# Expert stage of a mixture-of-experts layer: groups of 512 FF columns instead of 256, and a tree of width tests

## The diff under test

A group of an expert has 512 FF columns instead of 256 (seven groups instead of fourteen), and twelve units instead of six: four of gate, four of up (each two blocks of 128 rows x 512 columns, 2 KB a row instead of 1 KB), and four of down. Six units of the next expert are rounded and split ahead instead of two. The width 192 is dropped, and the tests form a tree: at most 128 first, then halves of the rest. The dense layer keeps its groups of 256. The wide form for more than 256 tokens alternates two sets of four PSUM banks between gate and up, and runs two groups in a loop body. In the narrow form the wait for the previous expert's output copies comes after the first gate and up, the wait for the split rows asks for this expert's first block only, and the turn of the next block stands between two halves of the last down product.

```diff
-FFN_G, EXP_G = FF // 256, FE // 256
+FFN_G, EXP_G = FF // 256, FE // 512
+EXP_D = 2 * EXP_G
+AHEAD = 6
...
-WIDTHS = [P, 192, 224, 256, 320, 384, 448, 512]
+WIDTHS = [P, 224, 256, 320, 384, 448, 512]
...
         def narrow_pe(eng, sw):
             def gate_up(g, units, w, first):
-                for half in range(2):
-                    c, d = units(2 * w + half)
+                for u in range(4):
+                    c, d = units(4 * w + u)
...
-                    for kk in range(4):
-                        k = 4 * half + kk
+                    for kk in range(2):
+                        k = 2 * u + kk
                         for j, (xt, wt) in enumerate(((HTH, WH), (HTH, WL), (HTL, WH))):
-                            ins = eng.matmul(PS[:, 2 * w, 0:256], xt[:, k, 0:P], wt[s][:, kk * 256:(kk + 1) * 256],
+                            ins = eng.matmul(PS[:, w, :], xt[:, k, 0:P], wt[s][:, kk * 512:(kk + 1) * 512],
...
-            for b in range(2):
-                ins = eng.matmul(PS[:, 4 + b, :], ZERO[:, 0:P], ZERO[:, :], start=True, stop=False,
-                                 skip_group_check=True)
-            ins.then_inc(dpart, DC * sw.G)
             for w in range(2):
                 gate_up(0, sw.unit0, w, True)
+
+            eng.wait_ge(y_out, 4 * sw.e + 4)
+            eng.wait_ge(sem("y_out_dve"), 4 * sw.e + 4)
+            for b in range(2):
+                ins = eng.matmul(PS[:, 4 + b, :], ZERO[:, 0:P], ZERO[:, :], start=True, stop=False,
+                                 skip_group_check=True)
+            ins.then_inc(dpart, DC * sw.G)
...
+            turn(sw.G - 1)
             block_gather(eng, sw.e + 1, 0, 6)
-            turn(sw.G - 1)
+            down(sw.G - 1, lambda j: sw.last(j - 8), range(2))
             block_turn(eng, sw.e + 1, 0, 6)
-            down(sw.G - 1, lambda j: sw.last(j - 4))
+            down(sw.G - 1, lambda j: sw.last(j - 8), range(2, 4))
...
+        def wide_pe(eng, sw, N):
+            small = N <= 256
+            def part(g, units, w, par, first):
+                for u in range(4):
...
+                    for fc in range(4):
+                        o = (PS[:, 2 * w + fc // 2, fc % 2 * 256:fc % 2 * 256 + N] if small else
+                             PS[:, 4 * (par ^ w) + fc, 0:N])
+                        for kk in range(2):
+                            k, f = 2 * u + kk, kk * 512 + fc * P
+                            for j, (wt, xt) in enumerate(((WH, HTH), (WL, HTH), (WH, HTL))):
+                                ins = eng.matmul(o, wt[s][:, f:f + P], xt[:, k, 0:N],
...
+            else:
+                with eng.Fori(0, EXP_G // 2) as i:
+                    for par in (1, 0):
+                        g = 2 * i + 2 - par
+                        for w in range(2):
+                            part(g, lambda j: sw.unit(g, j), w, par, False)
+                        down_wide(g - 1, lambda j: sw.unit(g, j), par, range(DC))
...
+        def expert_load(eng, sw):
+            def gu(units, g):
+                for w in range(2):
+                    for u in range(4):
+                        load(eng, *units(4 * w + u), up[w][:, ds(e * DC + 2 * u, 2), ds(g * 512, 512)], 2, 512)
...
-        def by_width(eng, count, body, widths=WIDTHS):
+        def by_width(eng, count, body, widths=WIDTHS, at=1):
             if len(widths) == 1:
                 body(widths[0])
                 return
-            with eng.If(count <= widths[0]):
-                body(widths[0])
+            with eng.If(count <= widths[at - 1]):
+                by_width(eng, count, body, widths[:at], (at + 1) // 2)
             with eng.Else():
-                by_width(eng, count, body, widths[1:])
+                by_width(eng, count, body, widths[at:], 2 if at == 1 else (len(widths) - at) // 2)
...
-        AHEAD = 2
...
-                pe.wait_ge(y_out, 4 * e + 4)
-                pe.wait_ge(sem("y_out_dve"), 4 * e + 4)
-                pe.wait_ge(te_l, TE_X + 8 * e + 8)
                 if N == P:
+                    pe.wait_ge(te_l, TE_X + 8 * e + 2)
                     narrow_pe(pe, sw)
                     return
-                swi_pe(pe, sw, N, next_block)
+                pe.wait_ge(te_l, TE_X + 8 * e + 8)
+                wide_pe(pe, sw, N)
```

More of the change, by code:

```diff
@@ L716, in program, with __init__, unit, unit0 @@
         class Swi:
-            def __init__(s, base, G, gb, x, e=0, ahead=0):
-                s.base, s.G, s.gb, s.x, s.e, s.ahead = base, G, gb + G * e, x + e, e, ahead
+            def __init__(s, base, G, gb, x):
+                s.base, s.G, s.gb, s.x = base, G, gb, x
             def unit(s, g, j):
-                return s.base + 4 + j, s.G * s.e + g - 1
+                return s.base + 4 + j, g - 1
             def unit0(s, j):
-                return s.base + j, s.G * s.e
+                return s.base + j, 0
             def last(s, j):
-                return s.base + 4 + j, s.G * s.e + s.G - 1
+                return s.base + 4 + j, s.G - 1
+        class Exp:
+            def __init__(s, base, e):
+                s.base, s.e, s.G, s.gb = base, e, EXP_G, FFN_G + EXP_G * e
+            def unit(s, g, j):
+                return s.base + 8 + j, EXP_D * s.e + 2 * g - 2
+            def unit0(s, j):
+                return s.base + j, EXP_D * s.e
+            def last(s, j):
+                return s.base + 8 + j, EXP_D * s.e + EXP_D - 2
         def used_at(c_d):
@@ L829, in silu0 @@
                     eng.wait_ge(unit_used, used_at(sw.unit(g, 1)))
-                eng.activation(SIL[:, :, 0:N], PS[:, 0:2, 0:N], ACT.Silu).then_inc(silu_done, 1)
-            for j in range(sw.ahead, 4):
+                eng.activation(SIL[:, :, :], PS[:, 0:2, :], ACT.Silu).then_inc(silu_done, 1)
+            for j in range(4):
                 round_unit(eng, *sw.unit0(j))
@@ L865, in body @@
                     rest_unit(eng, *sw.unit(g, j))
-                if not first and not small:
+                if not first:
                     take_down(g - 2)
@@ L872, in body @@
                 low_h(g - 1)
-            for j in range(sw.ahead, 4):
+            eng.memset(ACC[:, :, :], 0.0).then_inc(dve_acc, 1)
+            eng.wait_ge(dve_acc, 1)
+            for j in range(4):
                 rest_unit(eng, *sw.unit0(j))
@@ L886, in swi_dve @@
             low_h(sw.G - 1)
[L887 to L898, removed]
+            take_down(sw.G - 1)
             eng.wait_ge(dtaken, DC * (sw.gb + sw.G + 1))
@@ L908, in gate_up @@
             def gate_up(g, units, w, first):
-                for half in range(2):
-                    c, d = units(2 * w + half)
-                    if half == 0 and not first:
+                for u in range(4):
+                    c, d = units(4 * w + u)
+                    if u == 0 and not first:
                         eng.wait_ge(hm_done if w else silu_done, sw.gb + g)
@@ L926, in turn, with down @@
                 eng.wait_ge(hm_done, sw.gb + g + 1)
-                for fc in range(2):
-                    ins = eng.transpose(PS[:, 1, fc * P:(fc + 1) * P], SIL[:, 0, fc * P:(fc + 1) * P], ident)
+                for fc in range(4):
+                    ins = eng.transpose(PS[:, 2, fc * P:(fc + 1) * P], NSIL[:, fc * P:(fc + 1) * P], ident)
                 ins.then_inc(ht_done, 1)
[L931 to L934, removed]
+            def down(g, units, fcs):
+                for fc in fcs:
+                    c, d = units(8 + fc)
+                    if fc == 0:
+                        eng.wait_ge(hl_done, sw.gb + g + 1)
                     eng.wait_ge(split, used_at((c, d)))
-                    for ht, wt in ((HAH, WH), (HAH, WL), (HAL, WH)):
+                    for ht, wt in ((NHH, WH), (NHH, WL), (NHL, WH)):
                         for h in range(2):
-                            ins = eng.matmul(PS[:, 4 + h, :], ht[:, fc, 0:P], wt[c % RING][:, h * 512:(h + 1) * 512],
+                            ins = eng.matmul(PS[:, 4 + h, :], ht[:, fc, :], wt[c % RING][:, h * 512:(h + 1) * 512],
                                              start=False, stop=False, skip_group_check=True)
                     ins.then_inc(unit_used, 1)
+            for w in range(2):
+                gate_up(0, sw.unit0, w, True)
+            eng.wait_ge(y_out, 4 * sw.e + 4)
+            eng.wait_ge(sem("y_out_dve"), 4 * sw.e + 4)
             for b in range(2):
@@ L971, in body @@
                     round_unit(eng, *sw.unit(g, j))
+                if first:
+                    silu(0, used_at(sw.unit0(3)), False)
+                for j in range(2, 10):
+                    round_unit(eng, *sw.unit(g, j))
+                silu(g, used_at(sw.unit(g, 3)), True)
                 if not first:
-                    eng.wait_ge(hl_done, sw.gb + g - 1)
-                silu(g - 1, used_at(sw.unit0(1) if first else sw.unit(g - 1, 1)))
-                for j in range(2, 4):
+                    eng.wait_ge(unit_used, used_at(sw.unit(g - 1, 11)))
+                rounded_h(g - 1)
```

(150 more changed lines are left out.)

208 lines of the change are left out of this document (127 added, 81 removed).

## What the kernel has to compute

```python
def _swiglu(x, wg, wu, wd):
    return (jax.nn.silu(x @ wg) * (x @ wu)) @ wd

logits = xf @ w_router                     # (512, 8)
top_logits, top_idx = lax.top_k(logits, 2)
top_w = softmax(top_logits)
# every expert e: the rows of the tokens that chose it, y = _swiglu(rows, wg[e], wu[e], wd[e])
# wg, wu: (8, 1024, 3584), wd: (8, 3584, 1024), float32
out = top_w[:, 0] * y_first + top_w[:, 1] * y_second
```

## Where the time went without the edit

| | |
|---|---|
| time, median of 3 runs | 3006.87 us (2998.79 to 3007.03) |
| the profiled execution, its span | 3004.5 us |
| TensorE (PE) busy | 2499.3 us (83%) |
| VectorE (DVE) busy | 1739.8 us (58%) |
| ScalarE (ACT) busy | 1223.7 us (41%) |
| DMA of q1 (the weights) | 448.47 MB, 44.7% of 16 engines |
| narrow gate and up, PE, three kinds of product | 1344 matmuls each, 390.8 + 383.9 + 383.8 us |

### Its profile

One profiled execution on the slowest core, in us unless ns is written; L12 is line 12 of the kernel. 1 busy time (PEld: TensorE's weight loads), 2 busy tenths in 40 slices (PEclk: granted clock), 3 DMA queues, 4 the chain that ended last, 5 costly groups with the idle time before them and its releaser, 6 DMA issues. The chain is left out here.

```text
span 3004.5 us, 42194 instructions
## 1 busy us (share of the span) xinstructions
PE 2499.3 (83%) x14338; PEld 2210.3 (74%) x14339; DVE 1739.8 (58%) x2082; ACT 1223.7 (41%) x1783; POOL 281.5 (9%) x264
## 2 busy tenths in 40 slices
PE   5978749999868787579898969976999997989892
PEld 4766637777756666369797969965888886979792
DVE  5544557544375455558686835533444435868686
ACT  2134422222221344147676734423222224757672
POOL 1130028300011300200000000000000000000004
PEclk9878879999988798779998989987999999999996
DMA  7645006432226310049797946541333334979793
GB/s 283 213 152 207 27 2 196 132 91 84 69 95 213 104 43 28 1 145 359 267 358 258 360 137 202 188 130 60 106 101 107 94 94 157 358 258 360 260 358 132
DMA packets 342901, 509.84 MB, mean 170 GB/s; under 512 B 17516, under 2 KB 272594, under 8 KB 342736
## 3 DMA queue, kind: packets, MB, share of 16 engines
q1 hardware_dynamic: 325936, 448.47, 44.7%
q0 software_dynamic: 15136, 53.27, 5.7%
q10 hardware_dynamic: 1664, 6.29, 0.5%
HBM read 480.71 MB, written 25.17 MB: 168 GB/s over the span
## 5 line engine op out<-in xcount | busy, mean ns | idle before, releaser
L205 DVE TENSOR_TENSOR WL<-RAW,WH 128x1024 fp32r<-128x1024 f32 (+1 forms) x802 | 979.7, 1265 | 545.0 <-ACT WH L199 540.1
L199 ACT CAST WH<-RAW 128x1024 fp32r<-128x1024 f32 (+1 forms) x802 | 807.6, 1047 | 502.4 <-PE PS L754 322.6
L754 PE MATMUL PS<-HTH,WH 128*128 128x448 f32 (+2 forms) x1248 | 429.7, 344 | 46.8 <-DVE WL L205 24.4
L754 PE MATMUL PS<-HTH,WL 128*128 128x448 f32 (+2 forms) x1248 | 427.2, 342 | 0.0
L754 PE MATMUL PS<-HTL,WH 128*128 128x448 f32 (+2 forms) x1248 | 426.6, 342 | 0.0
L920 PE MATMUL PS<-WH,HTH 128*128 128x256 f32 x1344 | 390.8, 291 | 0.0
L920 PE MATMUL PS<-WL,HTH 128*128 128x256 f32 x1344 | 383.9, 286 | 0.0
L920 PE MATMUL PS<-WH,HTL 128*128 128x256 f32 x1344 | 383.8, 286 | 0.0
L754 PEld LDWEIGHTS PS<-HTH,WH 128*128 128x128 f32 x1248 | 238.4, 191 | 76.9 <-issue 55.6
L920 PEld LDWEIGHTS PS<-WL,HTH 128*128 128x128 f32 x1344 | 261.5, 195 | 3.7
L920 PEld LDWEIGHTS PS<-WH,HTH 128*128 128x128 f32 x1344 | 261.4, 194 | 3.7 <-DVE WL L205 0.2
(11 more groups left out here) (248 smaller groups left out, 3788.5 us busy)
## 6 DMA issues: line engine op xcount, KB each, us to landing
RAW<-in_exp_w_gate SPq DMA_DIRECT2D x224, 512.0 KB, 5.4
RAW<-in_exp_w_up SPq DMA_DIRECT2D x224, 512.0 KB, 5.9
RAW<-in_exp_w_down SPq DMA_DIRECT2D x224, 512.0 KB, 4.6
MODW<-in_w_mod POOLq DMA_DIRECT2D x80, 512.0 KB, 4.2
RAW<-in_w_in SPq DMA_DIRECT2D x32, 512.0 KB, 4.9
expert_rows<-ZERO SPq DMA_DIRECT2D x4, 4096.0 KB, 27.7
RAW<-in_ffn_w_gate SPq DMA_DIRECT2D x22, 512.0 KB, 3.8
RAW<-in_ffn_w_up SPq DMA_DIRECT2D x22, 512.0 KB, 3.8
```

Source lines behind the costliest of these rows:

```text
L199: eng.copy(WH[s][:, 0:n], RAW[s][:, 0:n]).then_inc(rounded, 1)
L205: eng.tensor_tensor(WL[s][:, 0:n], RAW[s][:, 0:n], WH[s][:, 0:n].bitcast(fp32), SUB).then_inc(split, 1)
L754: ins = eng.matmul(PS[:, 2 * w + fc, 0:N], wt[s][:, o:o + P], xt[:, k, 0:N], start=(k == 0 and j == 0), stop=(k == DC - 1 and j == 2))
```

## Expected

Two bounds at once in narrow experts: TensorE's stream, and 3.1 MB of weights a group through equally full DMA engines. Savings of 20 + 35 + 24 + 5 = 84 us gave 2923 us, range 2875 to 2968.

## Timing with the edit

The kernel now needs 1.5% less time.

The kernel takes 2956.64 us after the change (median of 4 runs, 2954.20 to 2960.57) against 3006.95 us before (median of 4): the ratio of the times is 0.985, with a 95% interval of 0.983 to 0.986. It is 50 us faster, where 84 us were forecast.

The account below looks back on a forecast made before the run.

Parts of the forecast that it names:

- Narrow groups: In narrow experts, 512 FF columns would take 17.0 us instead of 17.56, over 42 groups: 23 us, counted as 20 us.
- The condition on the transfers: Narrow experts' groups gain only if 2 KB rows transfer 3% faster than the 1 KB and 4 KB mix; otherwise about nothing.
- The handing over: Between experts, TensorE's 12.15 us standstill would shrink by 5 us at each of seven boundaries: 35 us.
- the sentence on the other side: Opposing case: dearer jumps, 10 us at eight experts, and four more units delaying output copies: some 3030 us; chance of slower 0.07.
- The tests: Ahead of expert 448, three failed tests instead of six, 5.9 us each: 18 us; ahead of 224, one fewer: 6 us.
- The wide form's loop: In the wide form of the expert stage, longer loop bodies would save perhaps 5 us.

## Afterwards

### Why the prediction held in direction and range, and which step failed

The kernel became 50 us faster, from 3006.95 to 2956.64 us, inside the forecast range of 2875 to 2968 us, with 2923 us as the likeliest. The main cause of the gain is the narrow experts' stream of matmuls: 512 FF columns take 16.88 us instead of 17.58, 29 us over 42 groups. The main cause of the missing 34 us is the new handing over between experts, which was to give 35 us and gave nothing; splitting six units ahead instead of two even costs 16 us in the expert stage.

- **Narrow groups, forecast 20 us, measured 29.** The mechanism was right. A matmul of 512 columns starts every 0.23 us, two of 256 columns every 0.24 us together. With the 512-column matmuls of gate and up cut in two and all else kept, a group went back from 16.88 to 17.44 us, the expert stage became 24 us longer, and the kernel took 2975.86 us. The group came out at 16.88 where 17.0 was forecast. The Trainium skill, "TensorE: Matmul & The Clock Gate", section "Back-to-back issue gap", gives about 131 ns for a sustained matmul of N=512 and 216 ns for an isolated one; here the stream of float32 products runs at 229 ns, and the measurement decides.
- **The condition on the transfers wasn't needed.** The forecast said that the groups would gain about nothing unless rows of 2 KB moved 3% faster. They did move faster, 375 GB/s against 357. But with gate and up put back to 1 KB rows, by two DMAs a unit, the groups stayed at 16.87 us; the time was 2959.18 us, 2.5 us more, and the expert stage 8.5 us longer. The smaller rows came at 365 GB/s, 2% short of the 373 GB/s that TensorE used. ScalarE waited for them at most units, 10 us in a stretch of 50 us, and the units in the rings kept that from TensorE for the seven groups of an expert. So the DMA engines were near their limit, as the forecast had it, but not yet TensorE's.
- **The handing over, forecast 35 us, measured about zero: this is the step that failed.** It said that TensorE would wait "for its own rows only" and find "six units split instead of two". Both happened. TensorE started 2.21 us after its last product instead of 12.15 us. But it ran dry after six units and stood still for 10.89 us, because ScalarE and VectorE made the next units only after going round their own loops, and the first of them came 3.65 us after ScalarE's return: a table load, the rounding and the splitting. The four more units put ScalarE's and VectorE's output copies off by 5 us, and that time is spent ahead of the jump. Between narrow experts gain and loss about cancel (0.2 us gained in one pair, 1.4 us lost in another). Before and after a wide expert they don't, because there TensorE needs a selection by VectorE, or the output copies, before it can use any unit: the way from the output of the expert of 448 to the next expert grew from 18.6 to 24.8 us, and was 18.6 us again with two units ahead. With two units ahead instead of six and nothing else changed, the kernel took 2936.21 us, 20 us faster than with the change, 16 us of it in the expert stage. With the old waits as well it took 2933.89 us, so the early start gains nothing either. I had the cost of four more units only in the sentence on the other side, not in the sum.
- **The tests, forecast 24 us, measured 7.** The wait ahead of the expert of 448 fell from 35.6 to 24.8 us, 11 us instead of 18. With the chain of tests put back it was 33.3 us, for two more failed tests: 3 to 4 us each, not 5.9. The forecast had divided the whole wait by six tests, though more than half of it stays with three tests. The wait ahead of the expert of 224 grew by 3.6 us, from 16.8 to 20.4, and fell to 15.4 us with two units ahead: that too is the units' cost.
- **The wide form's loop, forecast 5 us, measured 6.** The expert of 448 takes 430.2 us between its first product and its output transposes, 436.1 before. It was read from the two traces and not isolated, and the longer way out of that expert took it back.

The expert stage became 47.5 us shorter. The groups give 29 us, the wait ahead of the expert of 448 gives 11 us and its body 6 us; the wait ahead of the expert of 224 takes 4 us and the way out of the expert of 448 takes 6 us. The very first expert gives 6 us: TensorE's first instruction of the narrow form comes 12.2 us after the stage's first gather (1312.43 against 1300.2) instead of 18.2 us (1316.70 against 1298.5). Most of that is not the early start: before, VectorE cleared the tile ACC there, 3.47 us, which the new kernel leaves out at that place, and with the old waits and two units ahead put back into it the distance was 13.6 us. These terms add up to 42 us; the remaining 5 us are ascribed to no step. The differences outside the stage are the varying length of the part before it, and are credited to no edit.

The clock decided nothing: TensorE's granted clock was 1.00 of full speed, 2.4 GHz, inside narrow experts before and after. It fell to 0.50, 1.2 GHz, around the gaps, and there the matmuls of 512 columns start 0.43 us apart instead of 0.23 us, for 3 to 6 us after a restart. An estimate of what that costs, the busy time of TensorE in slices of 0.5 us times what the granted clock lacked of 1.00, is 32 us over the stage before, 30 us after, and 30 to 33 us in all six experiments.

### What to carry to other kernels

Here work stored ahead of a jump didn't help, because the engines that make it are those that everybody waits for after the jump: ask who makes the next piece, and when it can start. When a wait is taken away from one engine, follow the chain of the others to its end before counting the gap as saved; here the gap moved from the first unit to the seventh. A DMA share of 1.0 doesn't say who is the limit: here it was 1.04 at 357 GB/s, just what TensorE used, and 1.07 at 365 GB/s, less than it used. The waits of the engine that takes the data in say it: 0.4 us in one stretch of 50 us, 10 us in the other.

### What the runs showed of the hardware that was not expected

- Going round a loop with large bodies is dear: on ScalarE 8.3 to 8.7 us from the issue of the output copy to the next instruction in the kernel before, with nothing else in the profile, and on VectorE 3 to 4 us more for each test that fails and jumps over a body. The Trainium skill, "Runtime: NRT & Kernel Launch", section "Instruction fetch mechanics", says that a taken branch whose target lies outside the fetched window must wait for a DMA that fetches it; the waits here fit that, but no run isolates the fetch.
- ScalarE's way took 10.4 to 11.1 us in the new kernel with six units ahead and 8.1 to 8.3 us with two, and with the chain of tests it stayed at 10.6 us. With six units ahead more weight loads are in flight at that moment: in a window from the issue of the output copy to the next table load, the weight queue moved 1.47 MB with six units ahead (2772 to 2783 us) and 0.94 MB with two (2743 to 2752 us). That the loads slow the jump was not tried and stays open.
- Inside a narrow expert the weights moved at 375 GB/s in 2 KB and 4 KB rows with a DMA share of 1.01, and at 365 GB/s with a share of 1.07 when gate and up came in rows of 1 KB and ScalarE waited for them.
- A table load on ScalarE takes 1.28 us. One stands in the handing over between narrow experts, between ScalarE's return and the first new unit.
